# The third block's MLP: inner tiles squared on ScalarE, weight sums on GpSimd, modulation tiles dealt out anew

## The chip, the cores and the metric

The kernel runs on one core of a Trainium2 chip. The metric is device time of one execution in microseconds; the median of three runs before is 2818.4 us. The core has TensorE (PE), VectorE (DVE), ScalarE (ACT), GpSimd (POOL) and SyncE (SP), each with its own instruction queue in program order, and semaphores between them.

## What is computed

Four transformer blocks follow each other on 512 tokens of width 1024; the last two also see 256 context tokens (the third block updates them as well). Every block gets shift, scale and gate vectors from a modulation matrix of 1024 x 6144. The change lies in the MLP of the third block, whose core is

```python
def _mlp(h, w1, w2):
    return jnp.square(jax.nn.relu(h @ w1)) @ w2

# third block (i = 0 of second_block)
x = x + gx2 * _mlp(_modulate(_rms(x, g), sx2, cx2), mlp_w1[0], mlp_w2[0])
ctx = ctx + gc2 * _mlp(_modulate(_rms(ctx, g), sc2, cc2), mlp_w1[0], mlp_w2[0])

# fourth block: its vectors are made meanwhile
... = jnp.split(cond_x @ ada_w[1] + ada_b[1], 6)
... = jnp.split(cond_c @ ada_w[1] + ada_b[1], 6)
```

The inner width is 4096, that is 32 inner tiles of 128 rows by 768 columns (512 tokens, then 256 of context).

## The kernel before

**Precision.** Each fp32 operand is split into a high part (rounded by ScalarE into fp32r) and a low part (operand minus high part); a product is three matmuls: high x high, high x low, low x high. For a weight tile ScalarE writes `WH` from `RAW`, GpSimd writes `WL`.

**The stage `s_mlp`.** It is a hand-written list of jobs, `S_JOBS`, that each engine walks in the same order with its own part of each job. First come eight `up` jobs (inner tiles 0 to 7; tiles 0 and 1 were begun in the stage before). Then seven groups g = 0..6 of four `down` jobs (q = 4g..4g+3) follow, each group with the next four `up` jobs behind it (two after the sixth and two after the seventh group). An `up` job t multiplies a weight tile by the modulated input: 48 matmuls of 384 columns into `PAIR[t % 2]`. A `down` job takes two by two blocks of inner tiles and of second weights and needs seven products in place of eight (P1 to P7, six matmuls each), in the order P1, P7, (P3 of the job before), P6, P2, P4, P5. P6 uses the same PSUM bank as P1, so it waits for VectorE's read of P1 (`read`, L2853 for a whole half, L2856 and L2858 for a split half). The last P3 of a group runs inside the next `up` job. The up jobs that run beside group g's preparation are tiles 4g+4..4g+7; they are called its up stretch below, and the four positions in it u = 0..3.

**An inner tile before.** `relu(t)` on ScalarE copies the PSUM tile through Relu into `HF` (L1437 for 512 columns, L1438 for 256). `hidden(t)` on VectorE then reads PSUM again and multiplies, so that `HF` holds the square (L2798); its end is also what releases the PSUM pair (`bank_read`). Tiles 4g..4g+3 then become the group's seven right-hand combinations: high parts on ScalarE (`combined_hi`, L1406, L1408, L1411), four sums on VectorE (`combined`, L2809 to L2813, in the single buffer `TT4`), low parts on VectorE (`tile_low`, L2817, L2818) and on GpSimd (`combined_low`, L816).

**Second weights before.** For each q, `weights(q)` on VectorE makes four sums of the raw blocks (L2832 to L2836, 128x256 each) in `SS4[q % 2]`. `pair_hi(q)` on ScalarE rounds three raw blocks (L1397), waits for the sums (`s_weights`) and rounds them (L1400). `pair_low(q)` on GpSimd makes the low parts of the raw blocks (L808; P1 waits for it) and of the sums (L811; P7 waits for it).

**Modulation of the last block.** 48 tiles m = 144..191 of 128x1024 are brought by ScalarE's DMA queue (L1426) into two buffers and multiplied and summed by VectorE (`ada_mul`: L2871; for m < 160 also L2870, as those vectors are needed for the context too). `S_ADA[t]` says which tiles belong to up job t. On VectorE `ada_mul` stands in job t after the group's combinations and before `hidden(t)`. On ScalarE, behind `relu(t)`, each m of `S_ADA[t]` issues the load of m + 2, and that load waits for the multiplication of m (`ada_done`); whatever ScalarE has to do next waits behind it.

Of the kernel before, what the change touches and what calls it, by code (L numbers as in the profile page):

```python
# [103 lines left out]
def s_prod_count(g, name, d):  # L104
# [11 lines left out]
    "s_plain_hi": ("floor", 1),  # L116
    "s_raw_hi": ("lam_exp", 1),
    "s_raw_lo": ("gate_rows", 1),
    "s_relu": ("gates_pe", 1),
    "s_tile_hi": ("gate_cols", 1),  # L120
    "s_tile_lo": ("gate_cols_pe", 1),
    "s_weights": ("m_mb", 4),
# [6 lines left out]


S_ADA = {}
for _t, _n in zip(range(3, 32), (1, 1, 1, 2, 2) + (1,) * 9 + (2, 2, 3, 2, 2, 2, 3) + (2,) * 8):
    S_ADA[_t] = tuple(range(144 + sum(map(len, S_ADA.values())), 144 + sum(map(len, S_ADA.values())) + _n))


# [149 lines left out]
def build(nc, a, out):  # L285
    with ExitStack() as stack:
        sem_made = {}

        def S(name):
            if name in SEEN:  # L290
                return S(SEEN[name][0])
            if name not in sem_made:
                sem_made[name] = stack.enter_context(nc.semaphore(name))
            return sem_made[name]
# [303 lines left out]

        def hidden_ready(engine, t):

            if t < 2:
                engine.wait_ge(S("early_done"), t + 1)
            else:
                engine.wait_ge(S("bank_read"), up_job(t) + 1)

        def pair_slot(q):

# [133 lines left out]
        def _(pool):  # L741
# [60 lines left out]

            def s_mlp_pool():

                def pair_low(q):
                    j, slot = down_job(q), pair_slot(q)
                    pool.wait_ge(S("s_raw_hi"), again("s_raw_hi", q + 1))
                    pool.tensor_tensor(WLU[:, slot, 0:3], RAW[:, j % 2, 0:6].rearrange("p (a b) n -> p a b n", b=2),  # L808
                                       WHU[:, slot, 0:3].bitcast(F32), ALU.subtract).then_inc(S("s_raw_lo"), 1)
                    pool.wait_ge(S("hi_done"), j + 1)  # L810
                    pool.tensor_tensor(WLU[:, slot, 3:7], SS4[q % 2][:], WHU[:, slot, 3:7].bitcast(F32), ALU.subtract)\  # L811
                        .then_inc(S("lo_done"), 1)

                def combined_low(g, i):
                    pool.wait_ge(S("s_comb_hi"), again("s_comb_hi", 2 * g + i + 1))
                    pool.tensor_tensor(HCl[:, 3:7, i], TT4[:], HCh[:, 3:7, i].bitcast(F32), ALU.subtract).then_inc(S("s_comb_lo"), 1)  # L816

                def up_low(t):
                    lo(up_job(t), t % 4, up_job(t) % 2)

                for kind, n in S_JOBS:
                    if kind == "down":
                        if n % 4 < 3:
                            pair_low(n + 1)
                        elif n == 27:
                            up_low(30)
                            up_low(31)
                        else:
                            for u in range(2):
                                up_low(4 * (n // 4) + 8 + u)  # L830
                        continue
                    g, u = n // 4 - 1, n % 4
                    if n < 4:
                        up_low(n + 4)
                    elif n == 28:
                        combined_low(g, 0)
                        combined_low(g, 1)
                        pair_low(4 * g)
                    elif n < 28:
                        if u < 2 and n >= 8:  # L840
                            up_low(n + 2)
                        if u < 2:
                            combined_low(g, u)
                        if u == 2:
                            pair_low(4 * g)
# [216 lines left out]
        def _(act):  # L1062
# [311 lines left out]
            def s_mlp_act():  # L1374
# [53 lines left out]
                def relu(t):  # L1428
                    g, u = divmod(t, 4)
                    if t < 2:  # L1430
                        act.wait_ge(S("bank_read"), S_J0 + 2)
                    else:
                        act.wait_ge(S("pe_job"), up_job(t) + 1)
                    if g:
                        act.wait_ge(S("s_tile_lo"), again("s_tile_lo", 2 * (g - 1) + u // 2 + 1))
                    x, c = (SB[t][:, 0:T], SB[t][:, T:TC]) if t < 2 else (PAIR[t % 2][:, P:P + T], PAIR[t % 2][:, P + T:P + TC])
                    act.activation(HF[:, u, 0:T], x, ACT.Relu, bias=BSUM[:, t, 0:1] if t < 2 else 0.0)  # L1437
                    act.activation(HF[:, u, T:TC], c, ACT.Relu, bias=BSUM[:, t, 1:2] if t < 2 else 0.0).then_inc(S("s_relu"), 1)  # L1438

                for kind, n in S_JOBS:  # L1440
                    if kind == "down":
# [969 lines left out]
        def _(dve):  # L2411
# [378 lines left out]

            def s_mlp_dve():

                def hidden(t):
                    u = t % 4
                    dve.wait_ge(S("s_relu"), again("s_relu", t + 1))
                    x, c = (SB[t][:, 0:T], SB[t][:, T:TC]) if t < 2 else (PAIR[t % 2][:, P:P + T], PAIR[t % 2][:, P + T:P + TC])
                    for w, (part, cols) in enumerate(((x, slice(0, T)), (c, slice(T, TC)))):
                        ins = dve.scalar_tensor_tensor(out=HF[:, u, cols], in0=part, scalar=BSUM[:, t, w:w + 1] if t < 2 else 0.0,  # L2798
                                                       in1=HF[:, u, cols], op0=ALU.add if t < 2 else ALU.max, op1=ALU.mult)
                    ins.then_inc(S("early_done" if t < 2 else "bank_read"), 1)  # L2800

                def combined(g, i):
                    at_least(dve, S("s_comb_lo"), again("s_comb_lo", 2 * g + i))
                    if g and i == 0:
# [10 lines left out]
                def tile_low(g, i):  # L2815
# [1 line left out]
                    dve.tensor_tensor(HCl[:, 0, i], HF[:, 2 * i, 0:HALF_TC], HCh[:, 0, i].bitcast(F32), ALU.subtract)  # L2817
                    dve.tensor_tensor(HCl[:, 1:3, i], HF[:, 2 * i + 1].rearrange("p (h n) -> p h n", h=2), HCh[:, 1:3, i].bitcast(F32),  # L2818
                                      ALU.subtract).then_inc(S("s_tile_lo"), 1)

                def weights(q):
                    g, d = divmod(q, 4)
                    j, s = down_job(q), SS4[q % 2]
                    raw_landed(dve, j)
                    if d >= 2:
                        dve.wait_ge(S("lo_done"), j - 1)
                    elif d:
                        dve.wait_ge(S("s_comb_lo"), again("s_comb_lo", 2 * g + 2))
                    elif g:
                        dve.wait_ge(S("lo_done"), down_job(q - 2) + 1)  # L2830
                    a11, a12, a22, a21 = (RAW[:, j % 2, 2 * b:2 * b + 2] for b in range(4))
                    at = steps.mark(dve.tensor_tensor(s[:, 2], a22, a21, ALU.add))  # L2832
                    dve.tensor_tensor(s[:, 0], a11, a21, ALU.subtract)
                    dve.wait_ge(S("dve_step"), at)
                    link(dve.tensor_tensor(s[:, 1], s[:, 2], a11, ALU.subtract))  # L2835
                    dve.tensor_tensor(s[:, 3], a12, s[:, 1], ALU.subtract).then_inc(S("s_weights"), 1)  # L2836

                def read(q, name):
                    g, d = divmod(q, 4)
# [45 lines left out]
                for kind, n in S_JOBS:  # L2885
                    if kind == "down":
                        g, d = divmod(n, 4)
                        for name, e in S_ORDER[:-1]:
                            if (e == d and name != "P3") or (name == "P3" and e == d - 1):
                                read(4 * g + e, name)  # L2890
                        if d < 2:
                            weights(n + 2)
                        if d == 3:
                            dve.sem_inc(S("bank_read"), 4)
                        continue
                    g, u = n // 4 - 1, n % 4
                    if n in (4, 5) or 8 <= n < 28 and u < 2:
                        combined(g, u)
                    if n == 28:
                        combined(g, 0)  # L2900
                    if n == 30:
                        read(27, "P3")
                    elif n >= 8 and u == 0:
                        read(4 * g - 1, "P3")
                    if n in (4, 5) or 8 <= n < 28 and u < 2:
                        tile_low(g, u)
                    if n == 28:
                        tile_low(g, 0)
                        combined(g, 1)
                        tile_low(g, 1)  # L2910
                        weights(4 * g)
                    if n == 29:
                        weights(4 * g + 1)
                    if 4 <= n < 28 and u >= 2:
                        weights(4 * g + u - 2)
                    if n == 30:
                        plain_low(28)
                        plain_low(29)
                    if n == 31:
                        plain_low(30)  # L2920
                    for m in S_ADA.get(n, ()):
                        if m % 4 == 0 and m > 144:
                            ada_out(m - 4)
                        ada_mul(m)
                    hidden(n)
                plain_low(31)
                ada_out(NADA - 4)
                dve.wait_ge(S("s_read"), again("s_read", 28 * S_GROUPS))
# [540 lines left out]
```

## Time and profile before

| what | value |
|---|---|
| median of three runs | 2818.4 us (2817.34 to 2820.61) |
| profiled execution | 2816.66 us, its span 2814.8 us |
| mean granted TensorE clock | 0.992 |
| TensorE busy | 2730.3 us (97%) |
| VectorE, ScalarE, GpSimd busy | 1759.2, 1097.4, 1243.5 us |
| matmuls of the stage, L2333 and L2308 | 1556.3 to about 2070 us of the span |

The span runs from the first to the last instruction; the profiled execution's own time is 1.86 us longer than its span. Busy shares are averages over stages with different limits: the stage here is read by its own windows.

### The profile page before, as it was taken

What the parts mean: (1) busy time and instruction counts of PE and PEld (TensorE: products, weight loads), DVE (VectorE), ACT (ScalarE), POOL (GpSimd) and SP (SyncE); (2) the same over time, 40 slices, a digit from 0 to 9 for tenths busy, and PEclk for the clock granted to TensorE, in tenths of its full rate; (3) what the DMA queues carried; (4) which work ended last, traced back from release to release, by engine and by line L of the source; (5) the groups of instructions that cost most, each with busy time, mean ns of one, the idle gap of its engine ahead of it and who ended that gap; (6) DMA issues with size and microseconds to landing.
All of it is one profiled execution on the core that took longest, in us unless ns stands there. A gap on an engine that the chain in (4) does not pass through costs nothing. (4 is left out here: it accounts for less than half of the span.)

```text
span 2814.8 us, 37528 instructions
## 1 busy us (share of the span) xinstructions
PE 2730.3 (97%) x13862; PEld 2341.3 (83%) x13862; DVE 1759.2 (63%) x2771; ACT 1097.4 (39%) x1763; POOL 1243.5 (44%) x603
## 2 busy tenths in 40 slices
PE   7999999999999999999999899989899999999999
PEld 5877788888777788888999899889898977888887
DVE  7757477765456599977335888787773587442111
ACT  4345433334565533234223322222243348543222
POOL 3542654446422644446223455545455233344443
PEclk9999999999999999999999999999999999999999
DMA  7450255543422355542111322333232122122222
GB/s 279 158 194 31 91 196 189 202 152 119 149 68 71 105 194 184 198 157 82 60 53 61 120 90 98 119 121 120 86 113 79 60 91 75 60 91 96 97 98 90
DMA packets 92577, 330.52 MB, mean 117 GB/s; under 512 B 10372, under 2 KB 11140, under 8 KB 92296
## 3 DMA queue, kind: packets, MB, share of 16 engines
q1 hardware_dynamic: 81216, 289.14, 29.9%
q10 hardware_dynamic: 11208, 39.33, 4.2%
q8 instruction: 97, 1.59, 0.2%
q14 instruction: 56, 0.46, 0.1%
HBM read 324.76 MB, written 2.10 MB: 116 GB/s over the span
## 5 line engine op out<-in xcount | busy, mean ns | idle before, releaser
L745 POOL TENSOR_TENSOR WL<-RAW,WH 128x1024 fp32r<-128x1024 f32 x364 | 906.1, 2492 | 1200.5 <-ACT WH L1069 683.8
L1144 ACT ACTIVATE WH<-RAW 128x1024 fp32r<-128x1024 f32 x164 | 172.7, 1053 | 206.4 <-PE pair L2050 151.6
L1069 ACT ACTIVATE WH<-RAW 128x1024 fp32r<-128x1024 f32 x169 | 178.1, 1055 | 128.2 <-DMA RAW<-in_wst 65.9
L2612 DVE SCALAR_TENSOR_TENSOR XT<-pair,GATE,XT 128x512 f32 (+1 forms) x92 | 69.0, 750 | 225.5 <-PE pair L2050 191.3
L2431 DVE CUSTOM_DVE_ANT_0 ADA<-ADA,CB 128x1024 f32<-128x1024 f32 x80 | 139.0, 1741 | 102.7 <-DMA ADA<-in_ast 100.8
L2050 PE MATMUL pair<-Hh,WH 128*128 128x512 f32 x432 | 168.5, 390 | 2.3 <-DVE Hl L912 2.3
L2050 PE MATMUL pair<-Hh,WL 128*128 128x512 f32 x432 | 168.1, 389 | 0.0
L2050 PE MATMUL bank<-U1h,WL 128*128 128x512 f32 x432 | 168.1, 389 | 0.0
L2050 PE MATMUL bank<-U1l,WH 128*128 128x512 f32 x432 | 168.1, 389 | 0.0
L2050 PE MATMUL pair<-Hl,WH 128*128 128x512 f32 x432 | 168.1, 389 | 0.0
L2050 PE MATMUL bank<-U1h,WH 128*128 128x512 f32 x432 | 168.1, 389 | 0.0
L2050 PE MATMUL pair<-U1h,WH 128*128 128x512 f32 x400 | 155.7, 389 | 0.0
L2050 PE MATMUL pair<-U1l,WH 128*128 128x512 f32 x400 | 155.6, 389 | 0.0
L2050 PE MATMUL pair<-U1h,WL 128*128 128x512 f32 x400 | 155.6, 389 | 0.0
L2308 PE MATMUL bank<-HCh,WHU 128*128 128x384 f32 x308 | 107.1, 348 | 37.6 <-DVE XT L2853 28.0
L2333 PE MATMUL pair<-Uh,WH 128*128 128x384 f32 x480 | 122.3, 335 | 2.4 <-DVE HF L2798 2.3
L2333 PE MATMUL pair<-Uh,WL 128*128 128x384 f32 x480 | 121.8, 334 | 0.0
L2333 PE MATMUL pair<-Ul,WH 128*128 128x384 f32 x480 | 121.8, 334 | 0.0
L808 POOL TENSOR_TENSOR WLU<-RAW,WHU 128x768 fp32r<-128x768 f32 x28 | 52.2, 1865 | 137.9 <-ACT WHU L1397 137.9
L2747 DVE RECIPROCAL NRS<-NRS 128x512 f32<-128x512 f32 (+1 forms) x16 | 66.5, 4153 | 72.0 <-ACT NRS L983 61.4
L2050 PE MATMUL pair<-Ul,WH 128*128 128x512 f32 x272 | 105.8, 389 | 0.0
L2050 PE MATMUL pair<-Uh,WL 128*128 128x512 f32 x272 | 105.8, 389 | 0.0
(540 smaller groups left out, 7362.4 us busy)
## 6 DMA issues: line engine op xcount, KB each, us to landing
RAW<-in_wst SPq DMA_DIRECT2D x394, 512.0 KB, 3.3
ADA<-in_ast SPq DMA_DIRECT2D x144, 512.0 KB, 4.6
ADA<-in_ast ACTq DMA_DIRECT2D x48, 512.0 KB, 3.3
NB<-in_nbias ACTq DMA_DIRECT2D x8, 768.0 KB, 4.4
XT<-in_xt SPq DMA_DIRECT2D x8, 256.0 KB, 13.1
STRIP<-in_strip ACTq DMA_DIRECT2D x8, 256.0 KB, 2.8
CB<-in_cb ACTq DMA_DIRECT2D x4, 512.0 KB, 4.5
out_xt<-XT SPq DMA_DIRECT2D x8, 256.0 KB, 2.0
```

The costliest lines, as they stand in the source:

```text
L745: pool.tensor_tensor(WL[:, s4], RAW[:, s2], WH[:, s4].bitcast(F32), ALU.subtract)\
L808: pool.tensor_tensor(WLU[:, slot, 0:3], RAW[:, j % 2, 0:6].rearrange("p (a b) n -> p a b n", b=2), WHU[:, slot, 0:3].bitcast(F32), ALU.sub ...
L1069: act.activation(WH[:, u], RAW[:, u % 2], ACT.Copy).then_inc(S("hi_done"), 1)
L1144: act.activation(WH[:, c % 4], RAW[:, c % 2], ACT.Copy).then_inc(S("hi_done"), 1)
L2050: mm = pe.matmul(bank_of(p, u)[:], w[:, u, k], x[:, k, 0:T], start=st and m == 0, stop=en and m == 2)
L2308: mm = pe.matmul(s_bank(q, role), w[:, slot, unit, k], x[:, comb, k], start=k == 0 and m == 0 and name in S_OPENS, stop=k == 1 and m == 2 ...
L2333: mm = pe.matmul(dst, w[:, t % 4, k], x[:, k, c:c + HALF_TC], start=k == 0 and m == 0, stop=k == KT - 1 and m == 2)
L2431: dve.tensor_tensor_reduce(tile, tile, cb[:, 0], 1.0, 0.0, ALU.mult, ALU.add, AD[:, u, 0:1])\
L2612: ins = dve.scalar_tensor_tensor(out=flat(XT[:, ds(jl, 1)]), in0=bank[:], scalar=gate_of(jl), in1=flat(XT[:, ds(jl, 1)]), op0=ALU.mult, op ...
L2747: link(dve.reciprocal(NRS[:, u % 2, 0:w], NRS[:, u % 2, 0:w]))
```

## The change

Three edits are made in the stage `s_mlp`, and nothing outside it.

1. `hidden` is gone from VectorE. ScalarE, after the two Relu instructions of tile t, waits for their end, releases the PSUM pair itself (`bank_read`, or `early_done` for tiles 0 and 1; the count of four that VectorE gave behind each group is folded into it), and squares `HF` in place with one instruction over 768 columns. `s_hidden` tells that the tile is ready.
2. `weights(q)` is gone from VectorE. GpSimd does the four sums as `weight_sums(q)`, just ahead of its own `pair_low(q)`.
3. `S_ADA` begins one tile earlier and deals the 48 modulation tiles otherwise. Before, up jobs 3 to 31 take 1,1,1,2,2, then nine times 1, then 2,2,3,2,2,2,3, then eight times 2. After, jobs 2 to 7 take 2 each, jobs 8 to 27 take 1,2,2,2 in each group, job 28 none and job 29 one.

```diff
@@ S_ADA
-for _t, _n in zip(range(3, 32), (1, 1, 1, 2, 2) + (1,) * 9 + (2, 2, 3, 2, 2, 2, 3) + (2,) * 8):
+for _t, _n in zip(range(2, 32), (2,) * 6 + (1, 2, 2, 2) * 5 + (0, 1)):
@@ hidden_ready
-            if t < 2:
-                engine.wait_ge(S("early_done"), t + 1)
-            else:
-                engine.wait_ge(S("bank_read"), up_job(t) + 1)
+            engine.wait_ge(S("s_hidden"), again("s_hidden", t + 1))
@@ s_mlp_pool
+                pool_steps = Steps(pool, S("pool_step"))
+
+                def weight_sums(q):
+                    g, d = divmod(q, 4)
+                    j, s = down_job(q), SS4[q % 2]
+                    raw_landed(pool, j)
+                    if d == 1:
+                        pool.wait_ge(S("s_comb_lo"), again("s_comb_lo", 2 * g + 2))
+                    if q >= 2:
+                        pool.wait_ge(S("lo_done"), down_job(q - 2) + 1)
+                    a11, a12, a22, a21 = (RAW[:, j % 2, 2 * b:2 * b + 2] for b in range(4))
+                    at = pool_steps.mark(pool.tensor_tensor(s[:, 2], a22, a21, ALU.add))
+                    pool.tensor_tensor(s[:, 0], a11, a21, ALU.subtract)
+                    pool.wait_ge(S("pool_step"), at)
+                    pool_steps.link(pool.tensor_tensor(s[:, 1], s[:, 2], a11, ALU.subtract))
+                    pool.tensor_tensor(s[:, 3], a12, s[:, 1], ALU.subtract).then_inc(S("s_weights"), 1)
+
                 def pair_low(q):
                     j, slot = down_job(q), pair_slot(q)
+                    weight_sums(q)
                     pool.wait_ge(S("s_raw_hi"), again("s_raw_hi", q + 1))
@@ s_mlp_act, relu
-                    act.activation(HF[:, u, T:TC], c, ACT.Relu, ...).then_inc(S("s_relu"), 1)
+                    at = steps.mark(act.activation(HF[:, u, T:TC], c, ACT.Relu, ...))
+                    act.wait_ge(S("act_step"), at)
+                    if t < 2:
+                        act.sem_inc(S("early_done"), 1)
+                    else:
+                        act.sem_inc(S("bank_read"), 5 if t >= 8 and S_JOBS[S_UP[t] - 1][0] == "down" else 1)
+                    act.activation(HF[:, u], HF[:, u], ACT.Square).then_inc(S("s_hidden"), 1)
@@ s_mlp_dve
-                def hidden(t):
...
-                    for w, (part, cols) in enumerate(((x, slice(0, T)), (c, slice(T, TC)))):
-                        ins = dve.scalar_tensor_tensor(out=HF[:, u, cols], in0=part, ...,
-                                                       in1=HF[:, u, cols], ..., op1=ALU.mult)
-                    ins.then_inc(S("early_done" if t < 2 else "bank_read"), 1)
-                def weights(q):
...
-                        if d < 2:
-                            weights(n + 2)
-                        if d == 3:
-                            dve.sem_inc(S("bank_read"), 4)
-                        weights(4 * g)
-                    if n == 29:
-                        weights(4 * g + 1)
-                    if 4 <= n < 28 and u >= 2:
-                        weights(4 * g + u - 2)
...
-                    hidden(n)
```

## Rows read from the trace of the kernel before

**Rows 1.** The page's first part: busy us (share of the span) and instructions.
```profile
PE 2730.3 (97%) x13862; PEld 2341.3 (83%) x13862; DVE 1759.2 (63%) x2771; ACT 1097.4 (39%) x1763; POOL 1243.5 (44%) x603
```
**Rows 2.** Waits of TensorE in the stage: us in total, times, longest.
```profile
PE bank L2308 <- DVE XT L2853: 28.0, 7, 6.6
PE bank L2308 <- DVE HF L2798: 9.5, 4, 7.2
PE pair L2333 <- DVE HF L2798: 2.3, 5, 1.0
```
**Rows 3.** Timeline of TensorE, starts of waits in the groups: start, us, [idle].
```profile
1616.08 0.69 PE L2308 MATMUL bank<-HCh,WHU 128*128 128x384 f32 x1 [5.32 <-DVE XT L2853]
...
1684.59 0.44 PE L2308 MATMUL bank<-HCh,WHU 128*128 128x384 f32 x1 [2.05 <-DVE XT L2853]
...
1822.58 0.69 PE L2308 MATMUL bank<-HCh,WHU 128*128 128x384 f32 x1 [6.57 <-DVE XT L2853]
...
2019.80 0.66 PE L2308 MATMUL bank<-HCh,WHU 128*128 128x384 f32 x1 [7.24 <-DVE HF L2798]
...
2025.96 0.44 PE L2308 MATMUL bank<-HCh,WHU 128*128 128x384 f32 x1 [1.99 <-DVE XT L2853]
```
**Rows 4.** Windows: busy time (instructions) by engine, granted clock, DMA share, GB/s.
```profile
1616.00:1622.00 6.00, 5.92 (x19) 5.92 (x20) 1.91 (x5) 0.83 (x1) 4.11 (x2) 0.53 0.30 103
...
1573.10:1606.50 33.40, 33.38 (x192) 33.26 (x192) 33.13 (x42) 11.64 (x17) 17.00 (x5) 1.00 0.29 95
```
**Rows 5.** Groups by line and form in the stage: busy us, mean ns | idle before.
```profile
L745 POOL TENSOR_TENSOR WL<-RAW,WH 128x1024 fp32r<-128x1024 f32 x31 | 76.3, 2475 | 73.7 <-ACT WH L1385 65.3 <-ACT WH L1421 8.4
...
L808 POOL TENSOR_TENSOR WLU<-RAW,WHU 128x768 fp32r<-128x768 f32 x28 | 52.2, 1865 | 137.9 <-ACT WHU L1397 137.9
...
L2798 DVE SCALAR_TENSOR_TENSOR HF<-pair,HF 128x512 f32<-128x512 f32 x30 | 20.5, 684 | 0.4 <-ACT HF L1438 0.4
L2870 DVE CUSTOM_DVE_ANT_0 AJ<-ADA,CB 128x1024 f32<-128x1024 f32 x16 | 19.5, 1220 | 0.5
...
L2818 DVE TENSOR_TENSOR HCl<-HF,HCh 128x768 fp32r<-128x768 f32 x14 | 13.3, 952 | 0.0
L2798 DVE SCALAR_TENSOR_TENSOR HF<-pair,HF 128x256 f32<-128x256 f32 x30 | 12.4, 412 | 0.0
L2833 DVE TENSOR_TENSOR SS<-RAW 128x256 f32<-128x256 f32 x28 | 11.6, 414 | 0.0
L1408 ACT ACTIVATE HCh<-HF 128x768 fp32r<-128x768 f32 x14 | 11.6, 832 | 0.0
...
L2817 DVE TENSOR_TENSOR HCl<-HF,HCh 128x384 fp32r<-128x384 f32 x14 | 7.8, 555 | 0.5
```
**Rows 6.** Timeline of VectorE, then of GpSimd, in the second up stretch.
```profile
1665.11 1.23 DVE L2870 CUSTOM_DVE_ANT_0 AJ<-ADA,CB 128x1024 f32<-128x1024 f32 x1
...
1666.27 4.52 DVE L2871 CUSTOM_DVE_ANT_0 ADA<-ADA,CB 128x1024 f32<-128x1024 f32 x1
...
1665.17 4.53 POOL L816 TENSOR_TENSOR HCl<-TT,HCh 128x1536 fp32r<-128x1536 f32 x1 [3.55 <-ACT HCh L1411]
```
**Rows 7.** Timeline of GpSimd: its nearest sum, an undisturbed L816, a slack.
```profile
1548.51 0.74 POOL L725 TENSOR_TENSOR UF<-CT,TT 128x256 f32<-128x256 f32 x1
...
2000.76 3.50 POOL L816 TENSOR_TENSOR HCl<-TT,HCh 128x1536 fp32r<-128x1536 f32 x1 [4.11 <-ACT HCh L1411]
...
2042.08 1.84 POOL L808 TENSOR_TENSOR WLU<-RAW,WHU 128x768 fp32r<-128x768 f32 x1 [3.40 <-ACT WHU L1397]
```
**Rows 8.** The page's DMA issues: KB each, median us to landing.
```profile
ADA<-in_ast ACTq DMA_DIRECT2D x48, 512.0 KB, 3.3
```
**Rows 9.** Timeline of ScalarE: the vectors' Silu; a job behind a waiting load.
```profile
1569.15 2.01 ACT L1485 ACTIVATE CB<-CB 128x1024 f32<-128x1024 f32 x2
...
1671.26 0.84 ACT L1397 ACTIVATE WHU<-RAW 128x768 fp32r<-128x768 f32 x1 [5.41 <-DVE AD L2871]
```
**Rows 10.** Timeline of TensorE just behind the stage.
```profile
2081.62 0.59 PE L2048 MATMUL pair<-Hh,WH 128*128 128x384 f32 x2 [1.80 <-issue]
```

More of the change, by code:

```diff
@@ L118 @@
     "s_raw_lo": ("gate_rows", 1),
-    "s_relu": ("gates_pe", 1),
+    "s_hidden": ("gates_pe", 1),
     "s_tile_hi": ("gate_cols", 1),
@@ L1437, in relu @@
                     act.activation(HF[:, u, 0:T], x, ACT.Relu, bias=BSUM[:, t, 0:1] if t < 2 else 0.0)
-                    act.activation(HF[:, u, T:TC], c, ACT.Relu, bias=BSUM[:, t, 1:2] if t < 2 else 0.0).then_inc(S("s_relu"), 1)
+                    at = steps.mark(act.activation(HF[:, u, T:TC], c, ACT.Relu, bias=BSUM[:, t, 1:2] if t < 2 else 0.0))
+                    act.wait_ge(S("act_step"), at)
[4 more added lines that the diff above has]
+                    act.activation(HF[:, u], HF[:, u], ACT.Square).then_inc(S("s_hidden"), 1)
                 for kind, n in S_JOBS:
@@ L2791, in s_mlp_dve @@
             def s_mlp_dve():
-                def hidden(t):
-                    u = t % 4
-                    dve.wait_ge(S("s_relu"), again("s_relu", t + 1))
-                    x, c = (SB[t][:, 0:T], SB[t][:, T:TC]) if t < 2 else (PAIR[t % 2][:, P:P + T], PAIR[t % 2][:, P + T:P + TC])
-                    for w, (part, cols) in enumerate(((x, slice(0, T)), (c, slice(T, TC)))):
-                        ins = dve.scalar_tensor_tensor(out=HF[:, u, cols], in0=part, scalar=BSUM[:, t, w:w + 1] if t < 2 else 0.0,
-                                                       in1=HF[:, u, cols], op0=ALU.add if t < 2 else ALU.max, op1=ALU.mult)
-                    ins.then_inc(S("early_done" if t < 2 else "bank_read"), 1)
                 def combined(g, i):
@@ L2819, in tile_low @@
                                       ALU.subtract).then_inc(S("s_tile_lo"), 1)
-                def weights(q):
[L2822 to L2836, printed above, removed]
                 def read(q, name):
```

## The prediction

> **What bounds the kernel now.** The page comes first: TensorE is busy 97% of the span [rows 1], so only its holes can be won back, and the change touches one stage of some 514 us. Where it runs unhindered there, 192 matmuls (four up jobs) take 33.4 us, 0.174 each [rows 4]; 30 up jobs of 48 and 28 down jobs of 42 are 2616 matmuls, or 455 us. About 59 us are therefore holes and slow matmuls: all that an ideal change could gain. The waits say who ends the holes: VectorE, 39.8 us in 16 waits, 28.0 of them its reads of P1 (L2853) and 11.8 `hidden` (L2798) [rows 2]. The timeline puts them at one place: the first P6 of a group, which waits for the read of P1 because VectorE is still at the up stretch's work; 5.3, 2.05, 2.05, 6.6, 6.1 and 3.9 us in groups 0 to 5, and 7.2 and 2.0 us at P1 and P6 of group 6 ([rows 3] has five of these eight). A long hole costs twice: in the six microseconds after the first one the granted clock is 0.53, about 1.2 of 2.4 GHz, TensorE having idled 5.3 us before [rows 3, 4]. By the spacing of the matmuls behind them this adds 1.5 to 2.5 us to each of five holes.
>
> VectorE is full in the up stretches: busy 33.1 of 33.4 us in the first [rows 4]. But much of this is waiting inside instructions. A multiplication takes 1.22 us by its mean [rows 5], 1.15 from start to start, and one took 4.52 us while GpSimd's L816 ran; that L816, 3.50 us undisturbed [rows 7], took 4.53, having begun 0.06 us after a multiplication [rows 6]. So an instruction of VectorE that reads two SBUF operands and one of GpSimd take turns, and whoever comes second waits to the end. I call this the pair. In an up stretch it, and not VectorE alone, is what is short.
>
> **The change, part by part.**
>
> *Hidden.* 32 x (0.68 + 0.41) us, 0.95 from start to start, leave VectorE: 3.8 us a group [rows 5]. They read one operand from PSUM, and their means lie close to their shapes' cost although GpSimd was at work beside them: they never held the pair. What goes is VectorE's own time, and the chain relu, `hidden`, read of P1.
>
> The Trainium skill says so as a rule (SBUF — State Buffer, Who interferes with whom): a VectorE instruction with at most one SBUF input does not contend with GpSimd, one with two does. By it the removal gives the pair nothing; were it otherwise, the pair would gain 3.8 us a group and my losses below would nearly vanish.
>
> *Square.* ScalarE pays 0.83 us a tile (L1408 is as wide) and some 0.1 for waiting on itself [rows 5]: 30 us over 514 on an engine that waits often, but in order, so that it delays the loads behind it.
>
> *Sums.* On VectorE each takes 0.41 [rows 5], 0.36 from start to start, 1.45 a q. GpSimd's nearest sum, also 128x256, takes 0.74 [rows 7]; four and a wait on itself are 3.0. Two of four q fall into an up stretch: the pair pays 6.0 there instead of 2.9. In the down jobs GpSimd waits 3.40 us before L808 [rows 7]; 3.0 fit in, 0.4 to spare, so they cost nothing there. Without that cover, each tenth over 0.85 us a sum would cost 14 x 0.4 us.
>
> *Modulation tiles.* The total is the same, but tiles 2 to 7 get 12 double multiplications instead of 7; counted in single ones, group 1's stretch gets 11 instead of 8, and those of groups 2 to 5 get 7 instead of 8, 9, 9 and 8. A load is issued only after the Square of the tile before it, lands 3.3 us later [rows 8], and ScalarE stands still while a load waits for its multiplication: 5.41 us before one `pair_hi` now [rows 9].
>
> *Group 0, +13 us.* The Silu ends at 1571.1 [rows 9], two Squares later 1573.1; there the multiplications begin. From then to the read of P1 the pair carries 24 multiplications x 1.15 = 27.6, two tiles' combinations and low parts 7.0 (five instructions of 384 columns and one of 768, twice, 0.55 and 0.95 each less some overlap [rows 5]), one L745 2.4 [rows 5], two L816 7.0 [rows 7], eight sums 6.0, L808 and L811 (as wide as L745) 4.3, and gaps between dependent multiplications about 1.5: 55.8 us. So the read begins near 1628.9 and P6 near 1629.4, against 1616.08 [rows 3]. On the way `relu(5)`, behind waiting loads, holds tile 7 back 3 us, and P1 waits for GpSimd till 1616; both lie inside the 13. Bounds: +5, if the sums and L811 (8.4) fall into gaps of VectorE; +17, if landings are not hidden either.
>
> *Group 1, +5.* The same account of its up stretch: 7.0 combinations, 11 multiplications 12.7, sums 6.0, GpSimd's other 16.1 (two L745, two L816, L808, L811): 41.8 us, where P6 is wanted 36.3 after the stretch began (four up jobs, P3, P1 and P7). Before it is 35.2. The hole grows from 2.05 to 5.5 and the clock falls with it, 1.5. Bounds 0 and +8.
>
> *Groups 2 to 5, -5 together.* The account gives 37.1, little over 36.3, but the last pair of loads decides. They leave behind the Square of u = 2, which stands behind `s_weights`, and the sums can't start before the second L816 is through: L745 and L816, the combinations that wait for their buffer, L745 and L816 again end 23.7 us after the stretch began, sums between multiplications 30, L1400, `relu` and Square 33; landing 37 and 38.4, two multiplications 39.6, the read 40.2. P6 waits 4 us, plus 1.5 of slow clock, in each: 22 us, against 18.6 of P6 holes, 2 of `hidden` waits and 6.5 of slow clock now. Bounds: -18, if single loads land in 3.3 and the clock holds; +4, if three transfers share the time (RAW's comes then too).
>
> *Group 6, -3.5.* P1 now waits for `hidden(28)`, itself behind a blocked multiplication, until 2019.8. After, L816 ends near 2012.4, sums 2015.5, L808 2017.4: P1 starts 2 us earlier and P6's 2 us hole goes, but P7 of the first two q waits 1 us each for L811; 1.5 more is slow clock. Bounds -7 and +1.
>
> *Behind the stage, -2.5.* Jobs 30 and 31 lose their multiplications and `hidden`, so the low part of tile 31 comes 1.8 us sooner and with it the residual that TensorE awaits for 1.8 us at 2081.6 [rows 10]. Bounds -4 and 0.
>
> Sum: 13 + 5 - 5 - 3.5 - 2.5 = +7 us. The profiled execution took 2816.7 us, 1.7 under the median; 2816.7 + 7 = 2823.7, and on the median's footing 2825.
>
> **Rivals.** *The relief works (faster).* If VectorE's own time and not the pair is short, it has about 36 us of work from 1573.1 in the first stretch, is done near 1609, and reads P1 at once; the same in every group. The P6 and `hidden` holes go, 39.8 us and their slow clock 10, less 5 for small new ones: at best -45, 2773; half of it 2796. For it: VectorE ends nearly every hole [rows 2]. Against it: the 4.52 us multiplication [rows 6]. It decides from where group 0's P6 comes before 1612. Chance 0.2. The Trainium skill has this rule too (Perfetto Trace Analysis, Optimizing Scalar/DVE Operations): with VectorE saturated, moving work to ScalarE or even GpSimd may pay, though the shared port may spoil the latter; here the row speaks for the second half.
>
> *Gains and losses cancel (same).* Group 0 loses 8 instead of 13 and groups 2 to 5 win 8: within 0.2% of before, which is about what a measurement of this kernel can tell from no change. Chance 0.25.
>
> *GpSimd becomes the bound of the down jobs (much slower).* If a sum takes 1.0 us instead of 0.74, four take 4.1, over the slack of 3.4 by 0.7; P7 slips in 14 jobs by that, 10 us, and the up stretches by 2 us each: 2825 + 24 = 2849. Chance 0.07.
>
> **How the numbers follow.** My forecast, slower by 3 to 16 us through groups 0 and 1, has 0.48; its own range is 2821 to 2834. Cut at 0.2% (5.6 us): slower takes most of it and the third rival, 0.52; same 0.27; faster 0.21, nearly all the first rival. The range leaves 0.1 on either side: 2802, half way into the first rival, to 2840.
>
> **What would show it.** Right: group 0's P6 near 1629, its VectorE multiplications and GpSimd's sums both stretched to 1.5 to 3 us; P6 holes of about 4 us in groups 2 to 5; no L2798; GpSimd's wait before L808 in the down jobs gone from 3.4 to under 1 us. Wrong: multiplications at 1.2 us throughout and P6 holes under 2 us, or sums above 0.85 us where VectorE is idle.

## The result and the profile after

The changed kernel takes 2801.1 us (median of four runs, 2798.2 to 2802.7) against 2817.9 us before, a ratio of 0.9938 with a 95% interval of 0.9921 to 0.9955. It is 17 us faster; 2825 was forecast, in a range of 2802 to 2840. The sign was wrong, and so was the size.

Where the time went is read from the start of P6 of each group to that of the next, in the profiled execution of either kernel (spans 2814.8 and 2800.7 us).

| stretch of the span | before, us | after, us | forecast of the difference | measured |
|---|---|---|---|---|
| up to the stage's first matmul | 1556.3 | 1555.5 | 0 | -0.7 |
| group 0 | 59.8 | 70.8 | +13 | +10.9 |
| group 1 | 68.5 | 73.5 | +5 | +5.0 |
| groups 2 to 5 | 282.0 | 261.3 | -5 | -20.7 |
| group 6, to the stage's last matmul | 103.6 | 97.2 | -3.5 | -6.4 |
| behind the stage | 744.6 | 742.4 | -2.5 | -2.2 |

The differences are those of the unrounded times; their sum is -14.1 us of span. Groups 0 and 1 lost about what was forecast. Groups 2 to 5 won four times the forecast, beyond its bound of -18, and that alone turns the sign. The stage's first matmul comes between 1555.2 and 1557.0 in all twelve profiled kernels, whose work ahead of it is the same. Each stretch is read from one execution, so a difference of 1 or 2 us in one stretch of one kernel proves nothing by itself.

The page's first part, which answers to [rows 1]:

```profile
PE 2724.2 (97%) x13862; PEld 2335.2 (83%) x13862; DVE 1678.9 (60%) x2595; ACT 1122.5 (40%) x1795; POOL 1346.2 (48%) x715
```

The waits of TensorE in the stage, which answer to [rows 2] (L2848 is the read of P1, L1458 the release of the PSUM pair on ScalarE, L823 and L826 the low parts of raw blocks and sums on GpSimd):

```profile
PE bank L2329 <- DVE XT L2848: 19.5, 6, 7.2
PE bank L2329 <- ACTq L1458: 4.6, 1, 4.6
PE pair L2354 <- ACTq L1458: 4.0, 2, 3.1
PE bank L2329 <- POOL WLU L823: 3.4, 1, 3.4
PE pair L2329 <- POOL WLU L826: 2.1, 2, 1.3
```

VectorE ends 19.5 us of waits instead of 39.8; ScalarE and GpSimd, of which [rows 2] show none, end 14.1. The timeline of TensorE, which answers to [rows 3], shows where: P6 of groups 0 to 5, then P1 of group 6.

```profile
1626.30 0.69 PE L2329 MATMUL bank<-HCh,WHU 128*128 128x384 f32 x1 [7.15 <-DVE XT L2848]
...
1699.80 0.69 PE L2329 MATMUL bank<-HCh,WHU 128*128 128x384 f32 x1 [7.00 <-DVE XT L2848]
...
1765.19 0.44 PE L2329 MATMUL bank<-HCh,WHU 128*128 128x384 f32 x1 [0.84 <-DVE XT L2848]
...
1830.88 0.45 PE L2329 MATMUL bank<-HCh,WHU 128*128 128x384 f32 x1 [2.43 <-DVE XT L2848]
...
1896.93 0.44 PE L2329 MATMUL bank<-HCh,WHU 128*128 128x384 f32 x1 [1.23 <-DVE XT L2848]
...
1961.05 0.44 PE L2329 MATMUL bank<-HCh,WHU 128*128 128x384 f32 x1 [0.87 <-DVE XT L2848]
...
2010.12 0.66 PE L2329 MATMUL bank<-HCh,WHU 128*128 128x384 f32 x1 [4.55 <-ACTq L1458]
```

Two holes of 7 us in groups 0 and 1, and 0.8 to 2.4 us in groups 2 to 5, where before there were 2.05 to 6.6 us. The windows, which answer to [rows 4], are the six microseconds behind group 0's hole and the up stretch of group 2 from its seventh matmul up to its P6:

```profile
1626.20:1632.20 6.00, 5.90 (x22) 5.90 (x23) 2.26 (x6) 1.78 (x2) 5.09 (x4) 0.60 0.27 87
1728.83:1765.19 36.36, 35.52 (x205) 35.20 (x204) 26.09 (x32) 15.85 (x23) 27.68 (x14) 1.00 0.45 149
```

Behind the 7 us hole the granted clock is 0.60, a mean of the two levels 1.2 and 2.4 GHz; in the stretch of group 2 it is 1.00, and behind the holes under 1.5 us (groups 2, 4 and 5) the matmuls keep their distance of 0.174 us. VectorE is busy 26 of 36 us in that later up stretch, GpSimd 28.

### The profile page after: what moved, and what is told of

Its sections match the earlier page's. It is cut to its first block and busy times, and to the rows that moved or that the text cites. A ratio compares the mean times of both kernels' runs of the same rounds, so it can differ in the third digit from the quotient of the medians.

```text
span 2800.7 us, 37521 instructions
## 1 busy us (share of the span) xinstructions
PE 2724.2 (97%) x13862; PEld 2335.2 (83%) x13862; DVE 1678.9 (60%) x2595; ACT 1122.5 (40%) x1795; POOL 1346.2 (48%) x715
## 5 line engine op out<-in xcount | busy, mean ns | idle before, releaser
L2452 DVE CUSTOM_DVE_ANT_0 ADA<-ADA,CB 128x1024 f32<-128x1024 f32 x80 | 144.1, 1804 | 99.1 <-DMA ADA<-in_ast 96.9
L2329 PE MATMUL bank<-HCh,WHU 128*128 128x384 f32 x308 | 106.2, 345 | 27.7 <-DVE XT L2848 19.5
L2866 DVE CUSTOM_DVE_ANT_0 ADA<-ADA,CB 128x1024 f32<-128x1024 f32 x48 | 96.4, 2022 | 24.7 <-DMA ADA<-in_ast 24.0
L2071 PE MATMUL pair<-Uh,WH 128*128 128x512 f32 x272 | 105.8, 389 | 0.0
```

What stands on the lines that cost most here:

```text
L2071: mm = pe.matmul(bank_of(p, u)[:], w[:, u, k], x[:, k, 0:T], start=st and m == 0, stop=en and m == 2)
L2329: mm = pe.matmul(s_bank(q, role), w[:, slot, unit, k], x[:, comb, k], start=k == 0 and m == 0 and name in S_OPENS, stop=k == 1 and m == 2 ...
L2452: dve.tensor_tensor_reduce(tile, tile, cb[:, 0], 1.0, 0.0, ALU.mult, ALU.add, AD[:, u, 0:1])\
L2866: dve.tensor_tensor_reduce(ADA[:, m % 2], ADA[:, m % 2], CB2[:, 0], 1.0, 0.0, ALU.mult, ALU.add, AD[:, m % 4, 0:1])\
```

## The experiments

A kernel is made of three edits: H (hidden becomes a Square on ScalarE), S (sums on GpSimd) and D (the new deal). Four kernels first, each with one edit taken back or alone; ten in all. Times are medians; the kernel before, run beside them on the same chip, took 2817.7 us here.

**D alone.**

```diff
-for _t, _n in zip(range(3, 32), (1, 1, 1, 2, 2) + (1,) * 9 + (2, 2, 3, 2, 2, 2, 3) + (2,) * 8):
+for _t, _n in zip(range(2, 32), (2,) * 6 + (1, 2, 2, 2) * 5 + (0, 1)):
```

> The kernel before with the new deal of modulation tiles alone (weights' sums and hidden stay on VectorE). Theory 'deal': what groups 2 to 6 won comes from their fewer modulation tiles (7 multiplications a group instead of 8 to 9, none in group 6), what groups 0 and 1 lost from their many (24 and 11 instead of 14 and 8). Then this kernel shows group 0 about +11 us, group 1 about +5, groups 2 to 5 about -12 together or better, group 6 -7: 2814 us or less. Theory 'relief': what was won comes from VectorE's lost work, and the deal alone is only the loss of groups 0 and 1: 2826 us or more, and P6 holes of over 4 us stay in groups 3 to 5.

2821.1 us, ratio 1.0012 [1.0003, 1.0021]: a little slower, between the two expectations. By group: +14.3, +5.9, then -12.6 in groups 2 to 5, -0.9 in group 6. The deal moves time from the late groups to the early ones and gains nothing by itself. The hidden waits grow with it, since each `hidden` stands on VectorE behind all the multiplications of its job:

```profile
PE bank L2308 <- DVE XT L2853: 22.8, 7, 5.3
PE pair L2333 <- DVE HF L2798: 11.6, 4, 4.3
PE bank L2308 <- DVE HF L2798: 8.7, 3, 4.5
```

**H and S without D**, that is the changed kernel with the old deal.

```diff
-for _t, _n in zip(range(2, 32), (2,) * 6 + (1, 2, 2, 2) * 5 + (0, 1)):
+for _t, _n in zip(range(3, 32), (1, 1, 1, 2, 2) + (1,) * 9 + (2, 2, 3, 2, 2, 2, 3) + (2,) * 8):
```

> The changed kernel with the old deal of modulation tiles. Theory 'deal': without the deal there is no gain; groups 0 and 1 lose 1 to 4 us through the sums, groups 3 to 5 keep P6 holes of 4 to 7 us: 2820 us, within 5. Theory 'relief': groups 2 to 5 win some 20 us also without the deal, group 0 is no slower than before: 2785 to 2798 us.

2799.6 us, 0.9935 [0.9922, 0.9949]. The theory "deal" is refuted: without the deal the whole gain is there. Every group from 0 to 5 wins, 2.6, 1.8, 1.2, 2.3, 0.7 and 3.6 us. But groups 2 to 5 win 7.8 us together and not the 20 that "relief" expected. In the changed kernel's 20.7 us there the two shares add up: 12.6 that the deal alone gives, and takes back in groups 0 and 1, and 7.8 by H and S.

**H and D** (S undone).

```diff
 def pair_low(q):
     j, slot = down_job(q), pair_slot(q)
-    weight_sums(q)
...
+if 4 <= n < 28 and u >= 2:
+    weights(4 * g + u - 2)
```

> The changed kernel with the sums of weight blocks back on VectorE. Theory 'pair' (a two-operand instruction of VectorE and one of GpSimd take turns; sums on GpSimd hold the pair 0.74 us each instead of 0.36): group 0's P6 comes 3 to 5 us earlier than in the changed kernel, group 1's about 3, groups 2 to 5 lose nothing: about 2791 us. Theory 'relief': 2.9 us of sums come back onto VectorE in every up stretch and P6 waits for them: about 2809 us or more.

2799.8 us, 0.9935 [0.9921, 0.9948], between the two expectations. Group 0 takes 70.9 us, as with the sums on GpSimd (70.8), and not the 3 to 5 us less that "pair" expected: with 24 multiplications in the stretch it is the same whose time the sums take.

**S and D** (H undone).

```diff
-    act.activation(HF[:, u], HF[:, u], ACT.Square).then_inc(S("s_hidden"), 1)
...
+    hidden(n)
```

> The changed kernel with hidden back on VectorE (no Square on ScalarE). Theory 'pair': hidden never held the pair, so its removal was worth little: within 4 us of the changed kernel, 2798 to 2806 us. Theory 'relief': 3.8 us come back onto VectorE in every group, and with the slow clock behind longer holes the gain goes: 2818 us or more.

2802.0 us, 0.9945 [0.9932, 0.9959]. It lies in the span of "pair" and far from "relief". So far: D with either H or S gives all, D with neither gives nothing. The next two ask whether that also holds without D; the kernel before took 2817.8 us beside them.

**H alone**, in the kernel before.

```diff
+act.activation(HF[:, u], HF[:, u], ACT.Square).then_inc(S("s_hidden"), 1)
...
-hidden(n)
```

> The kernel before with the hidden edit alone (relu and Square on ScalarE; sums on VectorE, old deal). With the old deal both edits together gave 18 us. Theory 'either': VectorE's stream was too long by less than one of the two edits takes out of it, so that the second adds little: 2798 to 2804 us. Theory 'each its share': 3.8 us a group from hidden and 2.9 from the sums add up, and this one gives a little over half: 2806 to 2810 us. Theory 'pair' as it was predicted: hidden never held the pair, its removal gives 2 us of its own waits and some slow clock: 2812 to 2818 us.

2797.9 us, 0.9928 [0.9915, 0.9942]: 20 us from the edit to which the prediction gave its own waits and some slow clock. "Pair" as predicted is refuted, and so is "each its share".

**S alone**, in the kernel before.

```diff
 def pair_low(q):
     j, slot = down_job(q), pair_slot(q)
+    weight_sums(q)
...
-if 4 <= n < 28 and u >= 2:
-    weights(4 * g + u - 2)
```

> The kernel before with the sums on GpSimd alone (hidden stays on VectorE, old deal). Theory 'either': 2798 to 2804 us. Theory 'each its share': a little under half of 18 us: 2808 to 2812 us. Theory 'pair' as it was predicted (four sums hold the pair 3.0 us on GpSimd instead of 1.45 on VectorE, twice an up stretch): slower than before by up to 3 us a group, 2818 us or more.

2802.0 us, 0.9944 [0.9930, 0.9958]: "either" again; "pair" as predicted, 2818 or more, is refuted. With the old deal H gives 20 us, S 16, both together 18. In groups 1 and 2 the hole ahead of P6 goes from 2.05 us to 0.8 with H, 1.3 to 1.4 with S, and to nothing with both. Against that, with both TensorE waits 2.6 us for GpSimd's low parts (0.4 with H alone) and 5.8 us at P1 of group 6 (3.5 with H alone).

Why either does is to be read in the kernel before, at the end of its third up stretch, that of group 2. VectorE first, then GpSimd:

```profile
1741.85 1.22 DVE L2871 CUSTOM_DVE_ANT_0 ADA<-ADA,CB 128x1024 f32<-128x1024 f32 x1
...
1743.00 1.02 DVE L2798 SCALAR_TENSOR_TENSOR HF<-pair,HF 128x512 f32<-128x512 f32 x2
1743.93 1.68 DVE L2832 TENSOR_TENSOR SS<-RAW 128x256 f32<-128x256 f32 x1
1745.53 0.41 DVE L2833 TENSOR_TENSOR SS<-RAW 128x256 f32<-128x256 f32 x1
...
1746.66 1.22 DVE L2870 CUSTOM_DVE_ANT_0 AJ<-ADA,CB 128x1024 f32<-128x1024 f32 x1
...
1748.94 1.02 DVE L2798 SCALAR_TENSOR_TENSOR HF<-pair,HF 128x512 f32<-128x512 f32 x2
1749.88 0.61 DVE L2853 SCALAR_TENSOR_TENSOR XT<-bank,GATE,XT 128x384 f32<-128x384 f32 x1
...
1741.97 3.36 POOL L811 TENSOR_TENSOR WLU<-SS,WHU 128x1024 fp32r<-128x1024 f32 x1 [1.91 <-ACT WHU L1400]
1750.42 1.83 POOL L808 TENSOR_TENSOR WLU<-RAW,WHU 128x768 fp32r<-128x768 f32 x1 [5.09 <-ACT WHU L1397]
```

From 1745.33 on GpSimd does nothing for 5.09 us, and VectorE works without a gap: three sums, two multiplications, the last `hidden`, then the read for which P6 waits. Nothing is shared there. Whatever leaves VectorE in that tail shortens it: `hidden` 0.94 from start to start, the three sums 1.13. Counted instruction by instruction in the trace of before, `hidden` takes 4.4 us in each of the up stretches of groups 1 to 3, and 2.2 of them run beside an instruction of GpSimd; in groups 4 and 5 it is 0 and 1.1 of 4.4. So half or more of it was VectorE's time alone. The first four instructions show the rest of the picture: the `hidden` at 1743.00 ran beside GpSimd's L811 at its usual speed, and the sum behind it, with two SBUF operands, took 1.68 instead of 0.41.

The other groups end alike on GpSimd's side: in the 10 us ahead of P6 it is busy 0.1, 3.5, 3.5, 0.3, 0.1 and 1.7 us in groups 0 to 5. VectorE is busy 9.8, 10.0, 10.0, 6.9, 8.0 and 8.9 us: in groups 3 to 5 it stands still too, for the last loads, here in group 3, and only then come the last multiplication, `hidden` and the read:

```profile
1819.83 1.23 DVE L2871 CUSTOM_DVE_ANT_0 ADA<-ADA,CB 128x1024 f32<-128x1024 f32 x1 [2.95 <-DMA ADA<-in_ast]
```

So there too `hidden` lies in the tail, but its 0.93 us count for less than the 2.95 of the load. H alone takes 0.6 to 2.1 us off each of the six holes and leaves 5.7 and 5.5 us in groups 3 and 4. With it TensorE's waits in the whole stage fall from 39.8 to 29.3 us and the granted clock rises from 0.96 to 0.97.

**The last pair of loads**: the changed kernel, dealt 2,2,2,1 in groups 2 to 5.

```diff
-(2,) * 6 + (1, 2, 2, 2) * 5 + (0, 1)
+(2,) * 6 + (1, 2, 2, 2) + (2, 2, 2, 1) * 4 + (0, 1)
```

> The changed kernel with the tiles of groups 2 to 5 dealt 2,2,2,1 instead of 1,2,2,2: as many in each group, but one load fewer behind the third Square. Theory 'last loads' (the predicted mechanism with smaller sizes: the P6 holes of 1.0 to 2.6 us that are left come from the last pair of loads): these holes go to under 0.5 us, about 2794 us. Theory 'amount' (what counts is how much the pair has to carry in a stretch): holes stay within 1 us of what they were, 2799 to 2803 us; 2,2 early may even hold tile 12's successors up.

2797.2 us, 0.9930 [0.9916, 0.9943], 4 us less than the changed kernel against its own runs of before; the two intervals overlap, so the time alone does not settle it, but the holes do. The P6 waits of groups 2, 3 and 5, with as many multiplications as in the changed kernel:

```profile
1764.75 0.44 PE L2329 MATMUL bank<-HCh,WHU 128*128 128x384 f32 x1 [0.29 <-DVE XT L2848]
...
1828.20 0.44 PE L2329 MATMUL bank<-HCh,WHU 128*128 128x384 f32 x1 [0.16 <-DVE XT L2848]
...
1955.91 0.44 PE L2329 MATMUL bank<-HCh,WHU 128*128 128x384 f32 x1 [0.21 <-DVE XT L2848]
```

Group 4's is gone. Those groups take 256.3 us instead of 261.3. VectorE no longer stands still for a load ahead of its last multiplications in group 2, where in the changed kernel it waits 2.54 us. The mechanism of the prediction is right: the last position decides what hole is left. Its size was wrong. The edit takes a multiplication out of that position together with its load, so the two are not told apart by the time.

**A third deal** in the changed kernel.

```diff
-for _t, _n in zip(range(2, 32), (2,) * 6 + (1, 2, 2, 2) * 5 + (0, 1)):
+for _t, _n in zip(range(3, 32), (1, 1, 2, 2, 2) + (1,) * 8 + (1, 2, 2, 2) * 3 + (2, 1, 4, 4)):
```

> The changed kernel with a third deal: up jobs 3 to 7 take 1,1,2,2,2, jobs 8 to 15 one each, 16 to 27 1,2,2,2 in each group, 28 to 31 2,1,4,4. Multiplications by group: 16, 8, 8, 7, 7, 7, and 11 in jobs 28 to 31. Theory 'amount': group 0 costs 3 us more than with the old deal (1.35 us a multiplication), groups 3 to 5 some 13 less, the end up to 3 more: 2788 to 2794 us, faster than either kernel. Rival 'end': eight multiplications in jobs 30 and 31 hold up the low parts that the residual waits for, by 5 us or more: 2797 us or more.

2796.4 us, 0.9919 [0.9905, 0.9932], between the two expectations, and both mechanisms are seen. The stage ends 28 us earlier in the span than before, and behind it 7.8 us are lost, at two waits for the low parts of tiles 30 and 31:

```profile
2048.95 1.01 PE L2069 MATMUL pair<-Hh,WH 128*128 128x384 f32 x2 [4.27 <-DVE Hl L2878]
...
2059.32 1.01 PE L2069 MATMUL pair<-Hh,WH 128*128 128x384 f32 x2 [3.38 <-DVE Hl L2878]
```

The rival "end" is shown; it was given 5 us or more and the two waits are 7.7.

**The fitted deal**, by what these runs showed.

```diff
-for _t, _n in zip(range(2, 32), (2,) * 6 + (1, 2, 2, 2) * 5 + (0, 1)):
+for _t, _n in zip(range(3, 32), (2, 2, 2, 2, 1) + (2, 1, 1, 1, 2, 2, 1, 1) + (2, 2, 2, 1) * 3 + (2, 1, 2, 2)):
```

> The changed kernel with a deal by what the runs showed: up jobs 3 to 7 take 2,2,2,2,1, jobs 8 to 11 2,1,1,1, jobs 12 to 15 2,2,1,1, jobs 16 to 27 2,2,2,1 in each group, jobs 28 to 31 2,1,2,2. Theory 'amount and last loads': against the even deal 10 us come back behind the stage (two a job in 30 and 31 as before the change), groups 3 to 5 win 1 us each through the lighter last job, groups 0 and 1 lose 2.5 us each through one tile more: 2788 us, within 3. Rival: the tile more in groups 0 and 1 brings the slow clock back and eats the gain: 2794 us or more.

2787.4 us (2786.2 to 2788.4), 0.9893 [0.9877, 0.9910], as "amount and last loads" expected; the kernel before took 2816.2 beside it.

**The fitted deal with H alone**: the sums are back on VectorE.

```diff
-    weight_sums(q)
...
+if 4 <= n < 28 and u >= 2:
+    weights(4 * g + u - 2)
```

> The same fitted deal with hidden alone on ScalarE; the sums stay on VectorE. With the old deal the sums on GpSimd on top of hidden cost 1.7 us. Theory 'pair' (sums hold the pair longer on GpSimd): 1 to 5 us faster than the fitted deal with the sums on GpSimd, 2783 to 2787 us. Rival 'VectorE's time': 2.9 us of sums in each up stretch matter more when the loads no longer do: 2 us or more slower, 2790 us or more.

2784.6 us (2783.2 to 2785.2), 0.9881 [0.9865, 0.9898], the fastest version: 32 us under before and 15 under the changed kernel, each against its own runs of before. The runs of this kernel and of the one before it do not overlap, so on top of H the sums on GpSimd cost 2.8 us. With the old deal the medians stand 1.7 apart the same way, which those runs alone would not settle. "Pair" named the size, but its reason is not shown: with the sums on GpSimd the waits for VectorE's reads are shorter (7.1 us against 8.8), and those for GpSimd's low parts and for ScalarE longer (4.9 and 6.5 against 3.5 and 4.5). TensorE's largest waits in the stage of the fastest version:

```profile
PE bank L2311 <- DVE XT L2847: 8.8, 4, 4.5
PE bank L2311 <- ACTq L1440: 3.5, 1, 3.5
PE pair L2311 <- POOL WLU L808: 3.0, 2, 2.0
```

The difference to before by stretch, in us of the profiled spans, in one table:

| kernel | group 0 | group 1 | groups 2 to 5 | group 6 | behind |
|---|---|---|---|---|---|
| changed (H, S, D) | +10.9 | +5.0 | -20.7 | -6.4 | -2.2 |
| D | +14.3 | +5.9 | -12.6 | -0.9 | -2.0 |
| H, S | -2.6 | -1.8 | -7.8 | -0.3 | -3.4 |
| H | -3.3 | -4.4 | -9.7 | +2.3 | -1.9 |
| S | -0.6 | -1.7 | -6.9 | -2.7 | -3.1 |
| H, D | +11.1 | +4.5 | -22.4 | -4.8 | -3.4 |
| S, D | +12.8 | +5.3 | -21.0 | -6.2 | -1.9 |
| H, S, 2,2,2,1 | +10.9 | +3.7 | -25.7 | -5.5 | -3.3 |
| H, S, third deal | +0.3 | -2.9 | -23.2 | -2.6 | +7.8 |
| H, S, fitted | +2.5 | -0.4 | -24.1 | -3.6 | -3.3 |
| H, fitted | +2.1 | -1.1 | -26.8 | -3.2 | -2.1 |

## Why the prediction was wrong, point by point

**Group 0, +13: right in kind, 2 us too large.** P6 came at 1626.3, or 1627.0 on the clock of before, where the stage begins 0.7 later; 1629.4 was forecast. The table says that the deal did it: D alone costs 14.3, and H with S takes 2.6 off. The pair is seen at work in the profile after, here VectorE, then GpSimd in group 0:

```profile
1601.48 4.53 DVE L2866 CUSTOM_DVE_ANT_0 ADA<-ADA,CB 128x1024 f32<-128x1024 f32 x1
...
1606.16 1.53 DVE L2865 CUSTOM_DVE_ANT_0 AJ<-ADA,CB 128x1024 f32<-128x1024 f32 x1
...
1607.62 1.75 DVE L2866 CUSTOM_DVE_ANT_0 ADA<-ADA,CB 128x1024 f32<-128x1024 f32 x1
...
1610.12 1.73 DVE L2865 CUSTOM_DVE_ANT_0 AJ<-ADA,CB 128x1024 f32<-128x1024 f32 x1
...
1600.67 4.25 POOL L831 TENSOR_TENSOR HCl<-TT,HCh 128x1536 fp32r<-128x1536 f32 x1 [7.21 <-ACT HCh L1426]
1604.88 1.72 POOL L813 TENSOR_TENSOR SS<-RAW 128x256 f32<-128x256 f32 x1
1606.56 1.73 POOL L814 TENSOR_TENSOR SS<-RAW 128x256 f32<-128x256 f32 x1
1608.24 1.72 POOL L816 TENSOR_TENSOR SS<-SS,RAW 128x256 f32<-128x256 f32 x1
1610.04 0.72 POOL L817 TENSOR_TENSOR SS<-RAW,SS 128x256 f32<-128x256 f32 x1
```

Sums take 1.72 us behind a multiplication that runs, and 0.72 where the sum began first: the one at 1610.04 began 0.08 us ahead of a multiplication, and that took 1.73. Multiplications take 1.22, 1.5 to 1.75 or 4.53. They take turns, as the prediction had it.

**Group 1, +5: right in size.** Its hole grew from 2.05 to 7.0 us, where 5.5 had been forecast. The slow clock that the forecast counted here (0.76 in the six microseconds from 1699.80) falls into the next stretch of the table, so that +5.0 is in part luck.

**Groups 2 to 5, -5: the step that failed.** The account of the pair gave 37.1 us for their up stretches, and from the first matmul to P6 they took 37.4, 39.0, 37.8 and 37.4. The prediction then set this account aside for its walk to the last pair of loads, and the walk was 2.8 us too long: it gave P6 a hole of 4 us, and 0.8, 2.4, 1.2 and 0.9 us were measured. In group 2, counted from the first matmul of the four up jobs at 1727.79:

| step | forecast | measured |
|---|---|---|
| second L831 through | 23.7 | 23.3 |
| sums done | 30 | 28.2 |
| last pair of loads leaves | 33 | 30.2 |
| first of them multiplied from | 37 | 33.6 |
| second multiplied | 39.6 | 36.8 |
| read of P1 done | 40.2 | 37.4 |

These are its rows (GpSimd, ScalarE, ScalarE's queue, VectorE):

```profile
1746.59 4.54 POOL L831 TENSOR_TENSOR HCl<-TT,HCh 128x1536 fp32r<-128x1536 f32 x1 [3.55 <-ACT HCh L1426]
...
1752.78 1.71 POOL L814 TENSOR_TENSOR SS<-RAW 128x256 f32<-128x256 f32 x1
...
1754.46 0.73 POOL L816 TENSOR_TENSOR SS<-SS,RAW 128x256 f32<-128x256 f32 x1
1755.27 0.73 POOL L817 TENSOR_TENSOR SS<-RAW,SS 128x256 f32<-128x256 f32 x1
1755.57 1.51 DVE L2866 CUSTOM_DVE_ANT_0 ADA<-ADA,CB 128x1024 f32<-128x1024 f32 x1 [1.66 <-DMA ADA<-in_ast]
...
1757.96 0.85 ACT L1459 ACTIVATE HF<-HF 128x768 f32<-128x768 f32 x1
1757.99 0.82 ACTq L1441 DMA_DIRECT2D ADA<-in_ast  x2
...
1761.35 1.57 DVE L2866 CUSTOM_DVE_ANT_0 ADA<-ADA,CB 128x1024 f32<-128x1024 f32 x1 [2.54 <-DMA ADA<-in_ast]
```

All of the error lies ahead of the loads' leaving. Two of the four sums began while VectorE waited for its own load (the 1.66 us) and took 0.73. And the loads do not leave behind the Square, as the prediction's walk had it, but 0.03 us after its start. From there to the multiplication were 3.4 us, as [rows 8] say. So the chain was right and its terms summed to too much: 40.2 where 37.4 was measured. That the lighter last position shortens these holes again (0.3, 0.2, none and 0.2 us) bears the chain out. The Trainium skill states what lets the loads go (Perfetto Trace Analysis, DVE / Act Engine Instruction): the sequencer pushes an instruction into the engine's wait queue and is then ready for the next. By that rule a load may go while the engine still works on what stands ahead of it, and these two rows agree.

With holes of 0.8 to 2.4 us instead of 4, the clock holds as well: only behind group 3's are the matmuls spaced 0.32 for some time, which costs about 1.6 us (the granted clock is 0.72 in the six microseconds from 1830.88). The prediction had counted 6.5 us of slow clock in these groups before the change and 6 after it.

**Hidden, "never held the pair": true, and the wrong question.** That it does not contend is seen in its 1.02 us beside L811; the Trainium skill's rule (SBUF — State Buffer, Who interferes with whom) and the trace agree there. From it the prediction concluded that the removal was worth its own waits and some slow clock. But a stretch ends only when VectorE's queue has reached the read of P1. Its time counts wherever GpSimd is not what holds it up, and in the tail of each stretch GpSimd is idle for most of the time. H alone is worth 20 us. The rival "the relief works" named this; its milder case, 2796, is about what H alone gives. The prediction held one row against it, the 4.52 us multiplication of [rows 6], and that row lies in the middle of a stretch, not at its end. Its sign to look for, P6 of group 0 before 1612, is just met with H alone (1611.7, or 1612.8 on the clock of before); in the changed kernel the deal hides it.

**Sums, nothing in the down jobs: right.** GpSimd still waits before L823 there. Before the last one of each group it is 0.47 us, from the 3.40 of [rows 7], and before the one ahead of it 0.5 to 2.8; a sum takes 0.73 to 0.75 us. The two of group 2:

```profile
1773.73 1.84 POOL L823 TENSOR_TENSOR WLU<-RAW,WHU 128x768 fp32r<-128x768 f32 x1 [0.63 <-ACT WHU L1412]
...
1781.29 1.84 POOL L823 TENSOR_TENSOR WLU<-RAW,WHU 128x768 fp32r<-128x768 f32 x1 [0.47 <-ACT WHU L1412]
```

In the up stretches they were charged to the pair with 3.1 us a stretch, and nothing was set against it. S alone gains 16 us. It takes the sums out of VectorE's tail in groups 1 and 2, but that is the smaller part: TensorE's waits in the stage fall by 6.4 us (39.8 to 33.4), while the stage gets 11.8 shorter at a granted clock of 0.97 instead of 0.96, and 3.1 lie behind the stage. On top of H it costs 2.8 in the fitted deal. The Trainium skill (Perfetto Trace Analysis, Optimizing Scalar/DVE Operations) allows for both halves: with VectorE saturated, moving work to ScalarE or GpSimd may pay, and the shared port may spoil the latter. H and S alone agree with the first half. The 2.8 us would fit the second, but no run here shows that they are the port's.

**Group 6, -3.5: mis-sized, -6.4.** P6's hole went, as forecast. P1's fell by 2.7 us, from 7.24 to 4.55, where 2 were forecast. The term that was mis-sized is the 1 us charged to each of two P7s for L826: it did not come, the one such wait in this group is 0.07 us. What releases P1 is new: the Relu of tile 28 stands on ScalarE behind the rounding of the sums, which waits for GpSimd.

```profile
2008.11 1.06 ACT L1415 ACTIVATE WHU<-SS 128x1024 fp32r<-128x1024 f32 x1 [6.47 <-POOL SS L817]
```

**Behind the stage, -2.5: the size came out, and in part by luck.** The wait of [rows 10] is gone in the changed kernel, but two others grew, and TensorE's waits there fall only from 4.9 to 4.4 us. The rest goes with the clock. These are the 60 us from the stage's last matmul in the kernel before, in the changed one and with S alone; the granted clock stands third from the end:

```profile
2070.19:2130.19 60.00, 55.13 (x288) 51.65 (x288) 48.06 (x67) 32.37 (x45) 29.14 (x16) 0.91 0.26 88
2058.29:2118.29 60.00, 56.09 (x296) 51.02 (x296) 46.10 (x62) 34.00 (x47) 31.22 (x17) 0.94 0.24 80
2058.09:2118.09 60.00, 54.39 (x298) 48.74 (x297) 51.07 (x70) 33.59 (x47) 32.28 (x20) 1.00 0.26 88
```

With S alone, `hidden` and the multiplications of jobs 30 and 31 are still there, the wait of 1.8 us is too, and it is 3.1 us shorter all the same: its clock does not fall. Of the other kernels but the third deal, those at 0.94 are 1.9 to 2.2 us shorter than before, and those at 0.97 are 3.3 to 3.4. Why the clock falls in one and not in another is not shown.

## What to carry to other kernels

Where two engines share something, ask at each place which of them is at work alone. A hole is set by the last microseconds ahead of it, and an engine that has those to itself is short of time there, however much of the stretch it spends waiting for its turn. Two edits that take work out of the same tail need not add up (20 and 16 us alone, 18 together): what the second still gives is read only after the first. And work that fills gaps is dealt by stretch and by position: few pieces in a stretch's last position, since their transfers and multiplications end it, and few where the next stage waits: four a job in the last two jobs cost 7.8 us, two a job cost nothing that shows.

## What the runs showed of the hardware

A DMA that stands behind an ACTIVATE in ScalarE's program, with nothing else to wait for, left 0.03 us after the ACTIVATE began (1757.99 and 1757.96 in the changed kernel), not after its end 0.85 us later.

Two engines taking turns overlap a little. In group 0 a sum of GpSimd and a multiplication of VectorE follow each other every 1.68 us (sums begin at 1604.88, 1606.56 and 1608.24), where multiplications alone come every 1.15 and sums alone take 0.72: a sum between two multiplications costs VectorE 0.53 us, less than the sum itself.
